# Queries in PSUM banks of their own, squares summed by TensorE, and two heads' logits side by side in banks shared with the transposes

## The chip, the cores and the metric

The kernel runs as one program on all 8 cores of one Trainium2 chip. The metric is the device time in microseconds of the slowest core.

## The reference

One step of one layer of a streaming encoder, in float32, for 1024 prompt frames and, per running stream, 16 new frames over 1024 cached ones (8 streams).

```python
h = _rmsnorm(x, norm_mix_g)
proj = h @ w_in             # q | k | v | idx_q | idx_k | idx_w | glu | gate_a | gate_c
q, k = _rmsnorm(q, q_norm_g), _rmsnorm(k, k_norm_g); ik = _rmsnorm(ik, idx_k_norm_g)
score = sum over index heads of relu(iq . ik) * iw        # admissible chunks only
_, sel = lax.top_k(score, 256)
p = softmax(q . k[sel] * HEAD_DIM ** -0.5 + rel_bias)     # 8 heads of 64
attn_out = (p @ v[sel]) @ w_attn_out
u = glu_a * sigmoid(glu_b)
c = silu(layernorm(causal depthwise conv, 31 taps (u) + b))
conv_out = c @ w_conv_out
x = x + (sigmoid(gate_a) * attn_out + sigmoid(gate_c) * conv_out) @ w_out
x = x + SwiGLU(_rmsnorm(x, norm_ffn_g))
```

The outputs are x and the new k, v, index keys and last 30 rows of u. D_MODEL is 1024, 8 heads of 64, 512 convolution channels.

## The kernel before

Each core owns 128 prompt frames and one stream's 16 frames (144 columns, `OWN`; 174 with the convolution's history, `EXT`), and computes keys, values and index keys for all 1040 columns. Features lie on the partitions, frames on the columns. x comes in as 8 tiles of 128 features, after the owned columns, which come first in two parts (`X_PARTS`: features tiles 0 to 4 and 5 to 7).

**Order.** `program()` writes one list of steps, which TensorE walks (`PE_STEPS`) and by which ScalarE and VectorE find theirs; all wait for each other by counting semaphores. Each engine executes its own instructions in the order written. The steps are:
- `warm_up`, `norm_own` (mean square of the owned columns, with some matmuls of no use to the result around it, `idle_work`), the GLU products, index queries (`iq`), index weights (`iw`).
- 19 *units*: 0 to 3 are the query tiles (two heads each, 144 columns), 4 to 6 the index keys in three groups of columns, 7 to 18 the key tiles. Units from 4 on take 24 matmuls: weights and x are each split in a high and a low float32r part, and three of four products are summed. Each unit's squares go by ScalarE to a matmul with a matrix of means (`ms`), ScalarE makes the inverse root (`unit_root`), VectorE scales the unit and so empties its bank (`unit_done`). Between unit 4's mean square (`ms` 3 stands there) and unit 5 stand `bias` (the bias rows, one matmul that waits for a VectorE subtraction, `relb_made`), `iw_turn` and `norm` (mean squares of all columns, from `ssum`, which VectorE adds up from ScalarE's squares of the 8 tiles of x, in `x_low`).
- eight `score` steps (index scores of a head) between the key units; those of heads 0, 3 and 6 stand inside a unit, after half of its 8 slices. VectorE and ScalarE search the 256th largest score bit by bit while the units and then the 8 `value` steps run.
- attention: for position p in `ORDER` (0, 1, 2, 3, 4, 5, the stream, 6, 7): `logits`(p) on TensorE into banks 4 and 5; VectorE adds bias and mask, writes them to SBUF and so empties the banks (`biased`, two instructions a head); ScalarE takes the exponential; VectorE normalizes; TensorE transposes in `turn`(p) into banks 6 and 7, two steps later; ScalarE copies the lower half (`pt_low`), VectorE the upper (`pt_high`); after every second head comes the product with V (`pv`). Gates (`gate`, products of 8 matmuls) fill the steps, two each up to step 4 and then one. VectorE also does three convolution taps in each step, and in step 4 in their place the tie search of the streaming rows (`exclude(1)`).
- the rest of the convolution, the three products of the mixer, the FFN.

**Banks.** `job_banks()` gives products a bank in turn out of banks 0 to 3 (0 to 2 for units, whose mean squares go to bank 3). `begin` waits until the product that had the bank before has been emptied. Banks 4 to 7 belong to the other steps: `norm` uses 4 to 6, `norm_own`, the index weights and the bias rows bank 7.

**Logits.** For a head, `qz[:, u]` holds its 64 rows of queries and zeros in the other 64, so that the matmul runs over all 128 partitions, which are two heads' keys. Each float32 matmul is two records of MATMUL in the trace.

Of the kernel before, what the change touches and what calls it, by code (L numbers as in the profile page):

```python
# [34 lines left out]
KD = D // P  # L35
# [25 lines left out]
FAR = NP - NEAR  # L61
CONV_DVE = 2
WARM_UP = 17
KEEP_AWAKE = (4, 6)
LOW_AT = 6
HALF = 16
LS = PAST + QS
# [123 lines left out]
RING = 4  # L191


def job_banks():

    bank, before, last, turn = {}, {}, {}, 0
    for s in JOBS:
        ring = RING - 1 if s[0] in ("unit", "ms") or s in [("value", t) for t in range(3)] else RING
        if s[0] == "ms":
            b = RING - 1  # L200
        else:
            b, turn = turn % ring, turn % ring + 1
        bank[s], before[s], last[b] = b, last.get(b), s
    return bank, before
# [86 lines left out]
def build(nc, A, O):  # L291
    with ExitStack() as ctx:
# [88 lines left out]

        o = o_v
        esq, o = place(KD * EXT, o).rearrange("p (k t) -> p k t", k=KD), o + KD * EXT
        esum, o = place(2 * EXT, o).rearrange("p (e t) -> p e t", e=2), o + 352
        ssum, o = place(T, o), o + T
        erow, o = place(T, o), o + T
        brow, o = place(RN, o), o + RN
# [53 lines left out]
        gates, xown = own_tiles(2 * KD, o), own_tiles(KD, o + 2 * KD * OWN)  # L441
        attn = place(HP * OWN, o + 3 * KD * OWN).rearrange("p (c t) -> p c t", c=HP)
        assert o + (3 * KD + HP) * OWN <= o_kvh + KV_SLOTS * W

        own = slice(NP - P, T)
        ext = slice(T - EXT, T)
# [6 lines left out]
        def tok(t, n=P):  # L453
            return slice(t * n, t * n + n)
# [119 lines left out]
        def _(pe):  # L574
# [44 lines left out]
            def norm_own():  # L619

                pe.wait_ge(S("ones_made"), 3)
                for e in range(2):
                    pe.wait_ge(S("esq_summed"), e + 1)
                    l = mm(bank(7, EXT), ones_d, esum[:, e], start=e == 0, stop=e == 1)
                    if e:
                        l.then_inc(S("own_ms_made"), 1)
                    idle_work(KEEP_AWAKE[e])

            def norm():

                pe.wait_ge(S("xsq_summed"), KD - 1)
                for g, (o, w) in enumerate(GROUPS):
                    if g == NG - 1:
                        token_norms(bank(4 + g))
                    mm(bank(4 + g, w), ones_d, ssum[:, o:o + w]).then_inc(S("ms_made"), 1)
# [24 lines left out]
            def unit(u):  # L660

                kind, c, g = UNITS[u]
                if kind == "q":
                    product(("unit", u), h_own)
                    return
                n = 0 if kind == "ik" else 1 + c
                pe.wait_ge(S("kv_split"), n + 1)
                o, w = GROUPS[g]
                dst = begin(("unit", u))[:, 0:w]
                hi, lo = kvhi[:, KV_SLOT[n]], kvlo[:, KV_SLOT[n]]  # L670
                for k in range(KD):
                    if u == U_IK:
                        pe.wait_ge(S("h_split"), k + 1)
                    h = 3 * (u - U_K - 1)
                    if k == KD // 2 and h in INSIDE:
                        head_score(h)
                    r = slice(o, o + w)
                    mm(dst, hi[:, k], hhi[:, k, r], start=k == 0, stop=False)  # L678
                    mm(dst, hi[:, k], hlo[:, k, r], start=False, stop=False)  # L679
                    l = mm(dst, lo[:, k], hhi[:, k, r], start=False, stop=k == KD - 1)  # L680
                l.then_inc(S("job_done"), 1)
# [75 lines left out]

            def logits(p):
                u = ORDER[p]
                if p == 0:  # L760
                    pe.wait_ge(S("score_s_made"), 1)
                    pe.wait_ge(S("q_made"), 4 * HP)
                    pe.wait_ge(S("k_made"), len(UNITS) - U_IK)
                else:
                    pe.wait_ge(S("biased"), p)
                if u == H:
                    pe.wait_ge(S("kc_in"), 16)
                for o in range(0, NP, 512):
                    if u < H:
                        l = mm(bank(4, w=2)[:, o:o + 512], qz[:, u], kt[:, u // 2, o:o + 512])  # L770
                    else:
                        for c in range(HP):
                            l = mm(bank(4, w=2)[32 * c:32 * c + 32, o:o + 512], q_s[:, c], kct[:, c, o:o + 512])
                l.then_inc(S("logits_done"), 1)

            def logits_new():

# [4 lines left out]

            def turn(p):

                if p:
                    pe.wait_ge(S("pt_low"), p)
                    pe.wait_ge(S("pt_high"), p)
                pe.wait_ge(S("p_made"), p + 1)
                for k in range(KD):
                    l = nc.tensor.transpose(bank(6, w=2)[:, tok(k)], lp[p % 3][:, tok(k)], ident)  # L790
                l.then_inc(S("turned"), 1)

            def turn_new():
# [141 lines left out]
        def _(act):  # L935
# [163 lines left out]
            for step in STEPS[STEPS.index(("gate", 0)):]:  # L1099
# [9 lines left out]
                elif kind == "turn":  # L1109
                    act.wait_ge(S("turned"), i + 1)  # L1110
                    if i >= 4:
                        act.wait_ge(S("job_done"), JOB[consumer(i - 4)] + 1)
                    ac(pt[i % 4][:, 0:4], bank(6).rearrange("p (k q) -> p k q", k=4), ACT.Copy).then_inc(S("pt_low"), 1)
                elif kind == "turn_new":
                    ac(p_new[0:QS], done(step)[0:QS, 0:P], ACT.Copy).then_inc(S("p_new"), 1)
                elif kind == "pv":
# [34 lines left out]
        def _(dve):  # L1151
# [10 lines left out]
            ve.memset(eps, EPS).then_inc(S("ones_made"), 1)  # L1162
            ve.memset(ones_d, 1.0 / D).then_inc(S("ones_made"), 1)
            ve.memset(ones_c, 1.0 / CH).then_inc(S("ones_made"), 1)
            for e, (k0, k1) in enumerate(X_PARTS):
                dve.wait_ge(S("esq_made"), e + 1)
                ve.tensor_reduce(esum[:, e], esq[:, k0:k1].rearrange("p k t -> p t k"), AX.X, ALU.add)\
                    .then_inc(S("esq_summed"), 1)

            ve.memset(half_thr, 0.5)  # L1170
            ve.memset(half_bias, float(LS - 2 * TOPK + 1))
# [24 lines left out]
            def x_low(k):  # L1196
# [7 lines left out]
                if 0 < k < KD - 1:  # L1204
# [2 lines left out]
                ve.scalar_tensor_tensor(hlo[:, k], x[:, k], col("g_mix", k), hhi[:, k].bitcast(F32), ALU.mult, ALU.subtract)\  # L1207
                    .then_inc(S("h_split"), 1)
                if k == KD - 1:
                    add_squares()  # L1210

            def index_query(c):
# [60 lines left out]
            unit_done(0)  # L1273
            convolve(4)
            x_low(7)
            unit_done(1)
            unit_done(2)
            convolve(6)

            dve.wait_ge(S("bias_in"), 48)  # L1280
# [118 lines left out]
            def biased(p):  # L1399
# [6 lines left out]
                    dve.wait_ge(S("mask_made"), 1)  # L1406
                    dve.wait_ge(S("job_done"), JOB["value_s", 0] + 1)
                if u < H:
                    ch.link(bias_min(e[:, 0:FAR], bank(4, w=2)[:, 0:FAR], score[:, 0:FAR], 3e38, nmx_far[:, v]))
                    dve.wait_ge(S("near_made"), u + 1)  # L1410
                    bias_min(e[:, FAR:NP], bank(4, w=2)[:, FAR:NP], near_m[u % 2], nmx_far[:, v], nmx[:, v])\
                        .then_inc(S("biased"), 1)
                else:
                    dve.wait_ge(S("bias_s_made"), 1)
                    ch.link(bias_min(e[:, 0:PAST], bank(4, w=2), score_s[:, 0:PAST], 3e38, nmx_far[:, v]))
                    src = done(("logits_new", 0))
                    bias_min(e[:, PAST:LS], src[:, 0:QS], score_s[:, PAST:LS], nmx_far[:, v], nmx[:, v])\
                        .then_inc(S("biased"), 1)
# [22 lines left out]
            for step in STEPS:  # L1441
# [13 lines left out]
                elif kind == "turn":  # L1455
# [2 lines left out]
                    dve.wait_ge(S("turned"), i + 1)  # L1458
                    if i >= 4:
                        dve.wait_ge(S("job_done"), JOB[consumer(i - 4)] + 1)  # L1460
                    ve.tensor_copy(pt[i % 4][:, 4:8], bank(7).rearrange("p (k q) -> p k q", k=4)).then_inc(S("pt_high"), 1)
                elif kind == "conv_sum":
                    src = done(step)
                    ch.wait()
# [206 lines left out]
```

## Time and profile before

| | us |
|---|---|
| median of 3 runs | 445.45 |
| the three runs | 429.81, 445.45, 446.66 |
| the profiled execution | 427.78 |
| its slowest core, first to last instruction | 426.0 |
| spans of the 8 cores | 422.9 to 426.0 |
| TensorE busy | 413.4 (97%) |
| VectorE busy | 235.0 (55%) |
| ScalarE busy | 180.9 (42%) |
| GpSimd busy | 94.1 (22%) |
| DMA, share of 16 engines | 60.3% |

The trace is of the slowest core, core 2. A share of busy time is a mean over stages; 1.8 us of the profiled execution lie outside the span.

### The profile page before, as it was taken

The page shows a single profiled execution, that of the slowest core. Times are in us where ns is not written, and L with a number is a line of the kernel's source. Part 1 is how long each engine was busy: PE and PEld are TensorE (multiplying, and loading weights), DVE is VectorE, ACT ScalarE, POOL GpSimd, SP SyncE. Part 2 cuts the span into 40 slices and gives each one's busy share as a digit, 9 for nine tenths or more (in the row PEclk, how much of TensorE's full clock was granted, in tenths as well). Part 3 has the DMA queues.
Part 4 walks back from the last instruction along what each step waited for, and adds up shares of the span by engine and source line. Part 5 has one row for each costly group of instructions (what it writes and reads, how often), then busy time and mean ns, then how long its engine had stood idle before and what let it go on. Part 6 is the DMA issues. An engine that isn't in the chain of part 4 may idle for free.

```text
span 426.0 us, 7452 instructions; the slowest of 8 cores (422.9 to 426.0 us)
## 1 busy us (share of the span) xinstructions
PE 413.4 (97%) x2925; PEld 382.0 (90%) x2925; DVE 235.0 (55%) x512; ACT 180.9 (42%) x356; POOL 94.1 (22%) x164
## 2 busy tenths in 40 slices
PE   6999979999999999999999999999999999999997
PEld 6999979889789888878896788999999999999997
DVE  1467867987599889999789741533222222220000
ACT  2457654464349699699952347412100000000000
POOL 1011002111458888865413000000000000000000
PEclk9799989999999999999999999999999999999999
DMA  7999944401301300108999952778778888776882
GB/s 185 315 292 297 319 166 148 149 5 45 98 3 49 101 0 0 52 0 238 327 337 294 141 182 63 252 265 266 263 275 262 275 265 274 265 239 189 268 269 77
DMA packets 28489, 79.98 MB, mean 188 GB/s; under 512 B 4400, under 2 KB 10648, under 8 KB 28200
## 3 DMA queue, kind: packets, MB, share of 16 engines
q1 hardware_dynamic: 28456, 79.52, 60.3%
q8 instruction: 23, 0.38, 0.4%
q14 instruction: 10, 0.08, 0.1%
HBM read 76.59 MB, written 2.91 MB: 187 GB/s over the span
## 4 chain that ended last, share of the span: by engine, by line
PE 83%; DVE 10%; ACT 3%; issue 2%; DMA 2%; SPq 0%; DVEq 0%; ACTq 0%
PE ps L596 20%; PE ps L849 20%; PE ps L862 10%; PE ps L744 4%; PE ps L745 3%; PE ps L743 3%; PE ps L678 3%; PE ps L680 3%; PE ps L679 3%; PE ps L770 3%; PE ps L714 2%; DVE buf L1156 2%; DMA buf<-in_x 2%; PE ps L695 2%; PE ps L790 1%
## 5 line engine op out<-in xcount | busy, mean ns | idle before, releaser
L596 PEld LDWEIGHTS ps<-buf,buf 128*128 128x128 f32 x768 | 99.4, 190 | 4.8 <-issue 4.6
L596 PE MATMUL ps<-buf,buf 128*128 128x144 f32 (+1 forms) x768 | 100.8, 290 | 0.2 <-DVE buf L1475 0.2
L849 PE MATMUL ps<-buf,buf 128*128 128x144 f32 x704 | 86.6, 286 | 0.0
L849 PEld LDWEIGHTS ps<-buf,buf 128*128 128x128 f32 x704 | 86.4, 190 | 0.0
L678 PE MATMUL ps<-buf,buf 128*128 128x346 f32 (+1 forms) x120 | 41.6, 346 | 2.9 <-issue 2.3
L1291 DVE TENSOR_SCALAR_CACHE_REDUCE buf<-buf,buf 128x1024 uint8<-128x1024 f32 (+1 forms) x34 | 43.4, 1277 | 0.9
L862 PE MATMUL ps<-buf,buf 128*128 128x144 f32 x352 | 43.3, 286 | 0.0
L862 PEld LDWEIGHTS ps<-buf,buf 128*128 128x128 f32 x352 | 43.2, 190 | 0.0
L1038 ACT ACTIVATE buf<-buf,buf 128x1040 uint8<-128x1040 f32 x32 | 37.0, 1156 | 6.7 <-DVE buf L1313 3.4
L680 PE MATMUL ps<-buf,buf 128*128 128x346 f32 (+1 forms) x120 | 39.2, 327 | 0.0
L679 PE MATMUL ps<-buf,buf 128*128 128x346 f32 (+1 forms) x120 | 39.2, 326 | 0.0
L1147 ACT ACTIVATE buf<-buf 128x144 f32<-128x144 f32 x22 | 7.1, 322 | 73.9 <-DVE buf L1502 73.8
L1542 POOL TENSOR_TENSOR buf<-buf,buf 128x174 f32<-128x174 f32 x60 | 33.7, 561 | 5.0
L1541 POOL TENSOR_SCALAR buf<-buf,buf 128x174 f32<-128x174 f32 x60 | 31.9, 532 | 4.4
L678 PEld LDWEIGHTS ps<-buf,buf 128*128 128x128 f32 x120 | 23.2, 193 | 4.7 <-issue 3.6
L1505 DVE TENSOR_TENSOR buf<-ps,buf 128x144 f32<-128x144 f32 x22 | 6.8, 308 | 35.5 <-PE ps L849 35.5
L743 PE MATMUL ps<-buf,buf 128*128 128x512 f32 x64 | 25.6, 400 | 0.0
L744 PE MATMUL ps<-buf,buf 128*128 128x512 f32 x64 | 25.4, 397 | 0.0
L745 PE MATMUL ps<-buf,buf 128*128 128x512 f32 x64 | 25.1, 392 | 0.0
L1511 DVE TENSOR_TENSOR buf<-ps,buf 128x144 f32<-128x144 f32 x8 | 2.5, 308 | 40.3 <-PE ps L862 40.3
L1555 POOL TENSOR_TENSOR buf<-buf,buf 128x346 f32<-128x346 f32 (+1 forms) x15 | 15.5, 1033 | 39.9 <-ACT buf L977 39.7
L679 PEld LDWEIGHTS ps<-buf,buf 128*128 128x128 f32 x120 | 23.1, 193 | 1.1
(173 smaller groups left out, 568.5 us busy)
## 6 DMA issues: line engine op xcount, KB each, us to landing
buf<-in_w_main SPq DMA_DIRECT2D x92, 512.0 KB, 5.3
buf<-in_w_down SPq DMA_DIRECT2D x16, 512.0 KB, 6.4
buf<-in_w_kv SPq DMA_DIRECT2D x9, 512.0 KB, 8.4
buf<-in_x SPq DMA_DIRECT2D x8, 433.0 KB, 10.5
buf<-in_w_down SPq DMA_DIRECT2D x8, 384.0 KB, 4.6
buf<-in_cache_k SPq DMA_DIRECT2D x1, 2048.0 KB, 16.1
buf<-in_cache_v SPq DMA_DIRECT2D x1, 2048.0 KB, 21.7
bias_scr<-buf SPq DMA_DIRECT2D x1, 1536.0 KB, 6.0
```

Source lines behind the costliest of these rows:

```text
L596: l = mm(dst, w[:, k0 + k], v, start=k == 0, stop=k == len(src) - 1)
L678: mm(dst, hi[:, k], hhi[:, k, r], start=k == 0, stop=False)
L679: mm(dst, hi[:, k], hlo[:, k, r], start=False, stop=False)
L680: l = mm(dst, lo[:, k], hhi[:, k, r], start=False, stop=k == KD - 1)
L743: mm(dst, hhi[:, k, r], kvhi[:, s, k], start=k == 0, stop=False)
L744: mm(dst, hhi[:, k, r], kvlo[:, s, k], start=False, stop=False)
L745: l = mm(dst, hlo[:, k, r], kvhi[:, s, k], start=False, stop=k == KD - 1)
L849: l = mm(dst, tile(step)[:, k], h2[:, k], start=k == 0, stop=k == KD - 1)
L862: l = mm(dst, tile(step, i)[:, k - k0], hid[:, k], start=k == 0, stop=k == FT - 1)
L1038: ch.link(ac(hit_stream, keys, ACT.Sign, bias=half_thr, accum_out=half_sum))
L1291: ch.link(ve.tensor_scalar(hit, sc, t, None, op, ALU.add, accum_out=n))
L1542: l = gp.tensor_tensor(acc[:, j], tap, acc[:, j], ALU.add)
```

## The change

Four edits:
1. `norm_own`: VectorE's two sums over the feature tiles go. TensorE takes the sum itself, with 8 matmuls over the squares in place of 2 over partial sums, and the filler behind them is 5 matmuls in place of 4 and 6.
2. Units 1 and 2 (query tiles) get banks 4 and 5, with nothing to wait for. The other products move up in the turn of banks 0 to 3 (unit 4 had unit 1's bank and now has that of index query 0). VectorE evicts units 1 and 2 inside `x_low(7)`, ahead of the last sum of squares and no longer behind it. `norm` waits for all queries' evictions.
3. The score of head 0 stands before the last slice of its unit and no longer before the fifth.
4. In attention, two heads' logits are made in one step, from 64 rows each, with the heads alternating, into banks 4-5 and 6-7; the steps of the odd heads up to 7 are empty on TensorE. Even positions use banks 4-5 and odd ones 6-7, for logits and for transposes alike (`logit_bank`). So a turn waits for the eviction of the position two later (`biased`, p + 3), and a pair of logits waits for the copies of the transposes up to p - 2.

```diff
-KEEP_AWAKE = (4, 6)
+KEEP_AWAKE = 5
+ASIDE_BANKS = {("unit", 1): 4, ("unit", 2): 5}
...
     for s in JOBS:
+        if s in ASIDE_BANKS:
+            bank[s], before[s] = ASIDE_BANKS[s], None
+            continue
...
+        def logit_bank(p):
+            return bank(6 if p % 2 else 4, w=2)
...
             def norm_own():
                 pe.wait_ge(S("ones_made"), 3)
-                for e in range(2):
-                    pe.wait_ge(S("esq_summed"), e + 1)
-                    l = mm(bank(7, EXT), ones_d, esum[:, e], start=e == 0, stop=e == 1)
-                    if e:
-                        l.then_inc(S("own_ms_made"), 1)
-                    idle_work(KEEP_AWAKE[e])
+                for e, (k0, k1) in enumerate(X_PARTS):
+                    pe.wait_ge(S("esq_made"), e + 1)
+                    for k in range(k0, k1):
+                        l = mm(bank(7, EXT), ones_d, esq[:, k], start=k == 0, stop=k == KD - 1)
+                l.then_inc(S("own_ms_made"), 1)
+                idle_work(KEEP_AWAKE)
             def norm():
                 pe.wait_ge(S("xsq_summed"), KD - 1)
+                pe.wait_ge(S("q_made"), 4 * 3)
...
-                    if k == KD // 2 and h in INSIDE:
+                    if k == (KD // 2 if h else KD - 1) and h in INSIDE:
                         head_score(h)
...
             def logits(p):
                 u = ORDER[p]
+                if u % 2 and u < H:
+                    return
...
+                if p > 2:
+                    pe.wait_ge(S("pt_low"), p - 2)
+                    pe.wait_ge(S("pt_high"), p - 2)
...
-                        l = mm(bank(4, w=2)[:, o:o + 512], qz[:, u], kt[:, u // 2, o:o + 512])
+                        for e in range(2):
+                            l = mm(logit_bank(p + e)[:, o:o + 512], qz[half(e), u + e], kt[half(e), u // 2, o:o + 512])
+                            if o:
+                                l.then_inc(S("logits_done"), 1)
...
             def turn(p):
-                if p:
-                    pe.wait_ge(S("pt_low"), p)
-                    pe.wait_ge(S("pt_high"), p)
+                pe.wait_ge(S("biased"), min(p + 3, ATT))
+                if p > 1:
+                    pe.wait_ge(S("pt_low"), p - 1)
+                    pe.wait_ge(S("pt_high"), p - 1)
                 pe.wait_ge(S("p_made"), p + 1)
                 for k in range(KD):
-                    l = nc.tensor.transpose(bank(6, w=2)[:, tok(k)], lp[p % 3][:, tok(k)], ident)
+                    l = nc.tensor.transpose(logit_bank(p)[:, tok(k)], lp[p % 3][:, tok(k)], ident)
...
-            for e, (k0, k1) in enumerate(X_PARTS):
-                dve.wait_ge(S("esq_made"), e + 1)
-                ve.tensor_reduce(esum[:, e], esq[:, k0:k1].rearrange("p k t -> p t k"), AX.X, ALU.add)\
-                    .then_inc(S("esq_summed"), 1)
...
                 if k == KD - 1:
+                    unit_done(1)
+                    unit_done(2)
                     add_squares()
...
             x_low(7)
-            unit_done(1)
-            unit_done(2)
             convolve(6)
```

The evictions (`biased`, `pt_low`, `pt_high`) read from `logit_bank` in the same way.

## Rows read from the trace of the kernel before

**Rows 1.** Windows: stretch, TensorE, its loads, VectorE, ScalarE, GpSimd busy; clock; DMA share, GB/s.

```profile
16.00:18.00 2.00, 2.00 (x12) 2.00 (x12) 1.97 (x7) 1.98 (x2) 0.00 (x0) 0.75 1.01 327
16.00:44.00 28.00, 28.00 (x199) 27.75 (x199) 17.73 (x36) 16.39 (x22) 3.04 (x8) 0.98 0.97 302
...
58.00:60.00 2.00, 2.00 (x9) 2.00 (x8) 1.97 (x8) 0.00 (x0) 0.00 (x0) 0.50 0.36 143
```

**Rows 2.** Timelines at the start: start us, duration, engine, line; idle before and releaser.

```profile
8.03 1.68 ACT L1003 ACTIVATE buf<-buf 128x870 f32<-128x870 f32 x2 [6.01 <-DMA buf<-in_x]
8.99 2.35 DVE L1167 TENSOR_REDUCE buf<-buf 128x174 f32<-128x870 f32 x2 [7.81 <-ACT buf L1003]
10.83 0.92 PE L624 MATMUL ps<-buf,buf 128*128 128x174 f32 x2 [2.92 <-DVE buf L1167]
...
13.83 2.76 PE L617 MATMUL ps<-buf,buf 128*128 128x128 f32 x12
...
16.39 27.24 PE L596 MATMUL ps<-buf,buf 128*128 128x174 f32 x192
```

**Rows 3.** Timeline of TensorE: units 4, 5 and 6, bias, head score 0.

```profile
56.77 0.40 PE L678 MATMUL ps<-buf,buf 128*128 128x348 f32 x1 [2.30 <-issue]
...
62.55 0.91 PE L606 MATMUL ps<-buf,buf 32*128 32x384 f32 x2
...
67.23 0.58 PE L678 MATMUL ps<-buf,buf 128*128 128x346 f32 x1
...
71.63 0.59 PE L678 MATMUL ps<-buf,buf 128*128 128x346 f32 x1
...
83.73 1.16 PE L714 MATMUL ps<-buf,buf 128*128 128x512 f32 x4 [1.02 <-DVE buf L1156]
```

**Rows 4.** Timeline of TensorE, transposes of turn 3.

```profile
230.46 1.06 PE L790 MATMUL ps<-buf,buf 128*128 128x128 f32 x8 [0.69 <-issue]
```

**Rows 5.** DMA issued from 40.05 to 41 us (x, tile 7): size, us to landing.

```profile
buf<-in_x SPq DMA_DIRECT2D x1, 433.0 KB, 10.8
```

**Rows 6.** Timelines of ScalarE and VectorE, 50 to 61 us.

```profile
50.97 1.07 ACT L958 ACTIVATE buf<-buf 128x1040 f32<-128x1040 f32 x1
...
54.38 1.23 DVE L1202 TENSOR_TENSOR buf<-buf,buf 128x1040 f32<-128x1040 f32 x1
...
57.34 1.03 DVE L1246 SCALAR_TENSOR_TENSOR buf<-ps,buf,buf 64x128 f32<-64x128 f32 x4 [0.67 <-ACT buf L993]
...
60.27 0.27 DVE L1281 TENSOR_TENSOR buf<-buf,buf 32x128 f32<-32x128 f32 x1
```

**Rows 7.** The chain that ended last, attention: start us, us on the chain, what.

```profile
191.23 1.96 PE ps L596 x16
...
217.49 1.73 PE ps L770 x4
...
231.82 1.92 PE ps L773 x16
...
236.82 1.90 PE ps L805 x32
...
242.59 0.87 PE ps L790 x8
...
250.14 1.09 PE ps L790 x8
```

**Rows 8.** Timeline of ScalarE, step 3 of attention.

```profile
214.44 0.60 ACT L1113 ACTIVATE buf<-ps 128x512 f32<-128x512 f32 x1
214.92 1.16 ACT L1096 ACTIVATE buf<-buf,buf 128x1024 f32<-128x1024 f32 x1
```

**Rows 9.** Timeline of VectorE: evictions of heads 4 and 5, copy of turn 3.

```profile
219.25 0.96 DVE L1397 CUSTOM_DVE_ANT_0 buf<-ps,buf 128x768 f32<-128x768 f32 x1 [1.03 <-PE ps L770]
...
230.28 0.95 DVE L1397 CUSTOM_DVE_ANT_0 buf<-ps,buf 128x768 f32<-128x768 f32 x1
...
234.39 0.68 DVE L1461 COPY buf<-ps 128x512 f32<-128x512 f32 x1
```

More of the change, by code:

```diff
@@ L383, in build @@
         esq, o = place(KD * EXT, o).rearrange("p (k t) -> p k t", k=KD), o + KD * EXT
-        esum, o = place(2 * EXT, o).rearrange("p (e t) -> p e t", e=2), o + 352
+        o += 352
         ssum, o = place(T, o), o + T
@@ L769, in logits @@
                     if u < H:
-                        l = mm(bank(4, w=2)[:, o:o + 512], qz[:, u], kt[:, u // 2, o:o + 512])
+                        for e in range(2):
+                            l = mm(logit_bank(p + e)[:, o:o + 512], qz[half(e), u + e], kt[half(e), u // 2, o:o + 512])
+                            if o:
+                                l.then_inc(S("logits_done"), 1)
                     else:
                         for c in range(HP):
-                            l = mm(bank(4, w=2)[32 * c:32 * c + 32, o:o + 512], q_s[:, c], kct[:, c, o:o + 512])
-                l.then_inc(S("logits_done"), 1)
+                            l = mm(logit_bank(p)[32 * c:32 * c + 32, o:o + 512], q_s[:, c], kct[:, c, o:o + 512])
+                if u == H:
+                    l.then_inc(S("logits_done"), 1)
             def logits_new():
@@ L1112, in _ @@
                         act.wait_ge(S("job_done"), JOB[consumer(i - 4)] + 1)
-                    ac(pt[i % 4][:, 0:4], bank(6).rearrange("p (k q) -> p k q", k=4), ACT.Copy).then_inc(S("pt_low"), 1)
+                    ac(pt[i % 4][:, 0:4], logit_bank(i)[:, 0:512].rearrange("p (k q) -> p k q", k=4), ACT.Copy).then_inc(S("pt_low"), 1)
                 elif kind == "turn_new":
@@ L1408, in biased @@
                 if u < H:
-                    ch.link(bias_min(e[:, 0:FAR], bank(4, w=2)[:, 0:FAR], score[:, 0:FAR], 3e38, nmx_far[:, v]))
+                    ch.link(bias_min(e[:, 0:FAR], logit_bank(p)[:, 0:FAR], score[:, 0:FAR], 3e38, nmx_far[:, v]))
                     dve.wait_ge(S("near_made"), u + 1)
-                    bias_min(e[:, FAR:NP], bank(4, w=2)[:, FAR:NP], near_m[u % 2], nmx_far[:, v], nmx[:, v])\
+                    bias_min(e[:, FAR:NP], logit_bank(p)[:, FAR:NP], near_m[u % 2], nmx_far[:, v], nmx[:, v])\
                         .then_inc(S("biased"), 1)
@@ L1460, in _ @@
                         dve.wait_ge(S("job_done"), JOB[consumer(i - 4)] + 1)
-                    ve.tensor_copy(pt[i % 4][:, 4:8], bank(7).rearrange("p (k q) -> p k q", k=4)).then_inc(S("pt_high"), 1)
+                    ve.tensor_copy(pt[i % 4][:, 4:8], logit_bank(i)[:, 512:1024].rearrange("p (k q) -> p k q", k=4)).then_inc(S("pt_high"), 1)
                 elif kind == "conv_sum":
```

## Prediction

> **What bounds the kernel now.** I read stages by window first, then the idle time that stands before TensorE's instructions, then, for each such idle, the other engines' timelines. TensorE is busy for 413.4 of 426.0 us, so most of a saving would come through if nothing else turned late. The reader is to see that its idle time sits in a few places, and which engine ends it. At the start it idles 2.92 us for the two sums of squares, and its clock reads 0.75 over 16 to 18 us, that is half (1.2 of 2.4 GHz) until about 17 [rows 1, 2]. At 54.5 it idles 2.30 us before the first key unit; afterwards the clock is at half (58 to 60). At 83.7 it idles 1.02 us before the first head's score [rows 1, 3]. Until then the DMA is full: 0.97 of its time over 16 to 44, at 302 GB/s [rows 1]. In attention (191 to 258) it hardly idles, 0.69 us before the transposes of turn 3 [rows 4], but ScalarE and VectorE are close behind it.
>
> **Start, esq by TensorE.** The two reductions (2.35 us busy) go; the squares end at 8.03 + 1.68 = 9.7, the first part at 9.0. Six filler matmuls of 128 columns (12 records) take 2.76 at half clock, so one of 174 columns takes 0.46 x 174/128 = 0.6 there and eight take 5.0, at full clock 2.5: the mean square is ready at 11.5 to 14.0 instead of 13.8, where the filler starts. Idle before it shrinks from 2.92 to 1.1, so I take the full clock. Of the filler, 12 records after the last sum become 10, at full clock 1.1 us. The products begin near 12.7 instead of 16.4 [rows 2]: some 3.7 us earlier, at best.
>
> **What becomes of these 3.7 us.** Nothing, I think. The last tile of x is issued at 40.1 and lands 10.8 later, at 50.9 [rows 5], through a full DMA; issued earlier it waits in the same queue, and the 3% free over 16 to 44 are 0.9 us at most. ScalarE begins on it at 50.97, and only behind it come the squares of query 2 (needed by the mean square that TensorE does before the key unit), the index-query copies and the root of query 2, which releases VectorE at 57.34 [rows 6]. So TensorE, early, waits about 2.3 us at that mean square, till about 53.3.
>
> **Queries 1 and 2 in banks 4 and 5.** Unit 4 no longer waits for VectorE to empty query 1 (2.30 us, and the half clock behind it: unit 4 and its mean square take 62.55 - 56.77 = 5.78, unit 5 takes 71.63 - 67.23 = 4.40, so 1.4 us) [rows 3]. But the next thing in TensorE's order is the bias matmul, which waits for the VectorE subtraction behind query 2's eviction. That eviction starts at 57.34, bound by ScalarE's root; the subtraction is issued 2.9 us later [rows 6]. The change moves the last sum of squares, 1.23 us, in between. So the subtraction moves from 60.3 to 61.5 and is done at 61.8, against 62.55 for the bias matmul now [rows 3, 6]: the gain is 0.8 us, up to 1.7 if x lands 0.9 earlier. Ahead of it TensorE idles some 3 us. The two idles shown, 2.92 and 2.30 us, were both followed by half clock [rows 1 to 3]; this one costs 1.4 (the second) to 3.1 (half of the 6.2 us from 10.8 to 17, the first, at most). The norm's new wait for all queries is covered, since the bias stands behind the same eviction. Unit 5 then starts at 67.23 + (-1.7 to -0.8) + (1.4 to 3.1): -0.3 to +2.3.
>
> **Head score 0 at k = 7.** Three more slices of the unit, nine matmuls, go ahead of it; at 4.40 us for a unit of 24 that is 1.6 us, which covers the 1.02 idle [rows 3]. What waits for the score (ScalarE's relu) had waited anyway. Gain 1.0. Front in all: -1.3 to +1.3, and -1.5 more if the clock stays up; I take 0. The new order of banks 0 to 2 frees each a unit earlier or equally; I cost it at nothing, at worst a second eviction behind (0.6).
>
> **Pairs of logits.** One head takes 1.73 us over 128 rows, half of them zeros [rows 7]. Two matmuls on 64 rows each, into different banks, take between 1.73 for both (they overlap) and 3.46 (they don't). No row shows row halves. Column parts overlap: four heads' quarters take 1.92 for what one whole head takes 1.73, and 32 records on column halves 1.90, against 0.87 for 8 full transposes as wide [rows 7]. I take 1.8 a pair: four pairs save 6.7 us of TensorE's work; without overlap 0.
>
> The Trainium skill, "TensorE: Matmul & The Clock Gate", Part 3 (Packing small matmuls), measured 3.07 times for four row tiles; an estimate at that efficiency (0.77) is 3.46/1.54 = 2.25 us a pair, 0.5 more than the sum takes. Against the change speaks "TensorEngine Tiling (Array Packing)", Key Properties, by which changing the tiling mode drains the engine; by it, too, each pair would be somewhat over 1.73.
>
> **The waits that come with it.** Transposes and logits now share banks 4-5 and 6-7, so I walk TensorE's order with a gate at 1.96, transposes at 0.87, products with V at 1.90 [rows 7].
> - Gate 0, pair 0-1, gates 1 to 4, pair 2-3, gates 5 and 6, turn 0, gates 7 and 8, turn 1 give 214.2, from 191.23 and with 1.8 a pair; the evictions they wait for are all earlier. Now pair 4-5 needs both halves of turn 1 copied out. ScalarE is full until then: its copy of turn 0 is at 214.44, the exponentials of head 3 at 214.92 take 1.16, then come two gates' copies (0.5 together, an estimate from 144 columns against the 512 of that copy) and the copy, 0.6 [rows 8]: 217.1. **Wait 2.9**, and the pair starts where head 4's logits start now, 217.5.
> - Head 4's eviction stays at about 219 [rows 9]. Gates 9, 10, turn 2, pv 0, gate 11 end at 227.5. Turn 3 waited for turn 2's copies; now it needs head 5's eviction. On VectorE this stands behind the whole tie search of the streaming rows and turn 2's copy: 230.28, done at 231.7 [rows 9]. **Wait 4.0** instead of 0.69 [rows 4].
> - The stream's logits started at 231.82. They now need turn 3 copied; the copy follows the normalization and three taps and starts 4.1 us behind head 5's eviction, 234.4, done 235.1 [rows 7, 9]. **Wait 2.5.** So they start at 235.1, 3.3 us late.
> - From there TensorE is the bound again, but one head is missing: stream logits 1.9, gate 12, turn 4, pv 1, pair 6-7, gate 13, turn 5, gate 14 end at 248.7; turn 6 needs the last eviction, 249.1 (wait 0.4); turn 6, pv 2 end at 252.0, where turn 7 stood at 250.14 [rows 7]. **Attention +1.8 us.**
>
> That is at full clock. The waits of 2.9 and of 4.0 plus 2.5 are as long as, or longer than, the two that were followed by half clock. The first makes pair 4-5 slower and with it head 4's eviction and all behind it: +1.3 (1.73 at most, since only the pair is on the path until the tie search). The second slows the stretch from 235 on: 1.4 to 3.1, I take 2.0. Attention +5.1; 0 to 1.7 and 0 to 3.1 for the spells give +1.8 to +6.6. Behind it the stages are unchanged, and TensorE stays their bound.
>
> **Sum.** 0 + 5.1: span 426.0 to 431.1, the profiled execution 427.78 to 432.9 us, 1.2% more. The runs shown fall in two groups, 429.81 and 445.45 to 446.66, and the profiled execution lies 17.7 below their median; the change has no part in that. On the median the forecast is 450.5. Some 2% (9 us) is what a measurement can tell from no change.
>
> **Rivals.**
> 1. *Clock stays up in attention* (20%): +1.8, front -1.5 to 0: about 446.5 on the median, no change. For it: idles under 1.1 us left the clock alone. Against it: both longer ones did not.
> 2. *TensorE's savings come through* (20%): ScalarE's and VectorE's copies come sooner because everything ahead is sooner; -6.7 in attention, and in front the whole 2.3 + 1.4 + 1.0. Whole, -11.4 (434); part, -2 to -8. It decides if pair 4-5 starts before 215 and turn 3 before 229. Against it: VectorE's evictions of heads 4 and 5 stand 11.0 us apart with the tie search between them [rows 9], whatever TensorE saves. I give the whole 8%, the part 12%.
> 3. *Row halves don't overlap* (12%, the change doesn't do what it says): pairs at 3.46. Pair 4-5 ends at 221.7 instead of 218.9, though the first wait shrinks to 0.6 and its clock spell goes; the last pair adds 1.7. Attention +5.5, with one spell +8: 453.5, at the edge of 2%. It decides from about 3 us a pair.
> 4. *The clock falls at every new wait* (10%, slower): in front before the mean square and before the bias, 1.3 and 2.0 more than my zero, in attention 1.8 + 1.7 + 3.1: +9.9, 455.4. It decides once half clock lasts over 5 us after three of the waits.
> My forecast has 38%.
>
> **Range.** Of one group alone the cases span -4 to +9: 441 to 455 on the median. As the median may fall in either group of runs, the range goes from 428 (lower group, -2) to 456. Faster by over 2%: the whole of rival 2, 0.08. Slower by over 2%: rival 4, half of rival 3, some tail of my own, 0.20. Same 0.72.
>
> **What the new profile would show.** TensorE: a first product before 13.5; no idle before unit 4's first matmul but one of 2 to 3 us before query 2's mean square, and 3 us before the bias matmul; none before head score 0; pairs of 8 records in 1.7 to 1.9 us; idle of 2.9 before pair 4-5, 4 before turn 3, 2.5 before the stream's logits; granted clock under 1 near 218 to 222 and 233 to 240. The forecast is wrong if x's last tile lands well before 50, if the copies of turn 1 precede 216, or if the clock reads 1.00 all through attention.

## The result, and the profile after

| | before | changed |
|---|---|---|
| runs, us | 429.81, 445.45, 446.66, 495.86, 429.21, 429.22 | 436.96, 436.25, 436.46, 436.62, 450.38, 435.31 |
| profiled execution: time, span, us | 427.78, 426.0 | 436.96, 435.2 |
| TensorE busy, us | 413.4 | 414.7 |

The changed kernel takes 1.0161 times as long (95% interval 1.0138 to 1.0184): slower, by less than 2%. Ratios here and below leave out the runs that come out some 15 us or more longer, which the kernel before has too, so the two medians (437.63 and 436.54) don't show it. The forecast was +1.2%. The profiled executions differ by more, 9.2 us of span, as that of before was its quickest and that of the changed kernel one of its longest; 1.6% of 429 is 6.9 us.

**Where the 9.2 us of span come from.** The first gate of attention starts at 194.68 and no longer at 191.06 (3.6 us of front). The 191.23 of [rows 7] is the same gate on the chain, which counts it from the end of the matmul ahead; here both starts are those of the timeline, of which this is the row before:

```profile
191.06 2.12 PE L596 MATMUL ps<-buf,buf 128*128 128x144 f32 x16
```

From there to the transposes of turn 7 it is 258.91 - 194.68 = 64.2 us, where it was 250.14 - 191.06 = 59.1 (5.2 us of attention, before rounding 5.15); 0.4 more come at a new wait near the end. The slowest core has the longest attention of the eight: on the other seven it takes 62.5 to 63.7 us, while before it was 59.1 on all eight. The timeline at the start and in front, columns as in [rows 2]:

```profile
5.73 0.93 ACT L1023 ACTIVATE buf<-buf 128x870 f32<-128x870 f32 x1 [3.71 <-DMA buf<-in_x]
...
7.32 2.53 PE L634 MATMUL ps<-buf,buf 128*128 128x174 f32 x16
...
11.34 4.87 PE L605 MATMUL ps<-buf,buf 128*128 128x174 f32 x31 [0.37 <-DVE buf L1209]
...
53.81 0.51 PE L705 MATMUL ps<-buf,buf 128*128 128x144 f32 x2 [1.55 <-ACT buf L1013]
54.06 0.42 PE L688 MATMUL ps<-buf,buf 128*128 128x348 f32 x1
...
61.66 1.61 PE L615 MATMUL ps<-buf,buf 32*128 32x384 f32 x2 [3.27 <-issue]
...
66.13 3.55 PE L651 MATMUL ps<-buf,buf 128*128 128x1 f32 x18
...
70.42 1.00 PE L688 MATMUL ps<-buf,buf 128*128 128x346 f32 x1
...
```

Against [rows 2]: the products start at 11.34 and not at 16.39. Of these 5.05 us, 2.3 come from the data: the first squares start at 5.73 and not at 8.03, since x landed earlier on this core. From the squares to the products it is 5.6 us instead of 8.4, and that is the edit. Against [rows 3]: unit 4 (L688) starts 2.7 us earlier, its idle moved ahead of query 2's mean square (L705). The bias matmul (L615) waits 3.27 us and starts only 0.9 earlier. Then it turns: unit 5 is 3.2 later than 67.23, unit 6 (76.51) 4.9 later than 71.63. Nothing idles in between; the granted clock, the third number from the end of a row of windows (columns as in [rows 1]), says why:

```profile
60.00:62.00 2.00, 0.34 (x1) 0.37 (x2) 1.97 (x8) 0.21 (x1) 0.00 (x0) 0.61 0.00 0
62.00:64.00 2.00, 2.00 (x6) 1.24 (x6) 1.94 (x5) 0.00 (x0) 0.00 (x0) 0.50 0.03 8
...
72.00:74.00 2.00, 2.00 (x8) 2.00 (x8) 1.97 (x5) 0.55 (x3) 1.91 (x4) 0.50 0.28 103
74.00:76.00 2.00, 2.00 (x14) 2.00 (x13) 0.46 (x1) 1.26 (x2) 0.00 (x0) 0.97 1.03 372
```

From 62 to 74 it is half (1.2 of 2.4 GHz); all eight cores show such a stretch there, of 10 to 14 us. From the bias matmul to unit 5 it is 8.76 us instead of 4.68, unit 5 takes 6.09 instead of 4.40: 5.8 us. The bias waits for VectorE, answering to [rows 6]:

```profile
50.83 1.07 ACT L978 ACTIVATE buf<-buf 128x1040 f32<-128x1040 f32 x1 [1.97 <-DMA buf<-in_x]
...
57.20 1.03 DVE L1264 SCALAR_TENSOR_TENSOR buf<-ps,buf,buf 64x128 f32<-64x128 f32 x4 [1.86 <-ACT buf L1013]
58.26 1.24 DVE L1218 TENSOR_TENSOR buf<-buf,buf 128x1040 f32<-128x1040 f32 x1
59.42 1.94 DVE L1200 SCALAR_TENSOR_TENSOR buf<-buf,buf,buf 128x174 f32<-128x174 f32 x6
61.28 0.27 DVE L1297 TENSOR_TENSOR buf<-buf,buf 32x128 f32<-32x128 f32 x1
```

ScalarE starts on the last tile of x 0.14 us earlier (50.97 before), not five. Query 2's eviction (L1264) starts as before; behind it stand now the sum of squares (L1218) and the convolution taps, and then the subtraction (L1297) that the bias matmul needs.

Attention on TensorE, against [rows 4, 7]; pairs are L786, the stream's logits L791, turns L810:

```profile
194.68 2.13 PE L605 MATMUL ps<-buf,buf 128*128 128x144 f32 x16
196.74 1.99 PE L786 MATMUL ps<-buf,buf 64*128 64x512 f32 x8
...
209.48 4.16 PE L605 MATMUL ps<-buf,buf 128*128 128x144 f32 x32 [0.80 <-ACT buf L1122]
...
214.84 4.16 PE L605 MATMUL ps<-buf,buf 128*128 128x144 f32 x32 [0.33 <-ACT buf L1122]
...
220.75 1.99 PE L786 MATMUL ps<-buf,buf 64*128 64x512 f32 x8 [0.88 <-ACT buf L1133]
...
235.32 1.97 PE L810 MATMUL ps<-buf,buf 128*128 128x128 f32 x8 [3.52 <-DVE buf L1413]
238.81 3.64 PE L791 MATMUL ps<-buf,buf 128*32 128x512 f32 x16 [1.52 <-DVE buf L1477]
...
242.46 3.35 PE L605 MATMUL ps<-buf,buf 128*128 128x144 f32 x16
...
258.91 1.09 PE L810 MATMUL ps<-buf,buf 128*128 128x128 f32 x8
```

A pair (8 records on 64 rows, two heads) has its follower start 1.92 us later (198.66), where one head alone took 1.73. The new waits are 0.80 and 0.33 at gates, 0.88 before pair 4-5, 3.52 before turn 3, 1.52 before the stream's logits; the last work before full clock returns is gate 12 at 242.46 (3.35 us instead of 2.23). The windows there:

```profile
220.00:222.00 2.00, 1.25 (x6) 0.78 (x8) 0.61 (x1) 0.62 (x2) 0.00 (x0) 1.00 1.03 375
...
236.00:238.00 2.00, 1.29 (x7) 0.88 (x5) 2.00 (x5) 1.31 (x4) 1.67 (x3) 0.50 1.13 163
...
244.00:246.00 2.00, 2.00 (x16) 2.00 (x15) 1.78 (x7) 1.41 (x3) 0.00 (x0) 0.81 0.70 78
```

The clock stays up at pair 4-5 and is half from about 234.5 to 244.8.

VectorE's evictions of heads 4 and 5, against [rows 9]:

```profile
222.74 0.96 DVE L1413 CUSTOM_DVE_ANT_0 buf<-ps,buf 128x768 f32<-128x768 f32 x1 [2.13 <-PE ps L786]
...
233.78 0.95 DVE L1413 CUSTOM_DVE_ANT_0 buf<-ps,buf 128x768 f32<-128x768 f32 x1
...
237.88 0.68 DVE L1477 COPY buf<-ps 128x512 f32<-128x512 f32 x1
```

They stand 11.0 us apart, as before, with the tie search between them. Turn 3 now stands behind the second, and the stream's logits behind turn 3's copy, 4.1 us later.

### The profile page after: what moved, and what is told of

Same layout as the page of the kernel before. It is cut to its first block, busy times and chain, and to the rows that moved or that the text cites. A ratio compares the mean times of both kernels' runs of the same rounds, so it can differ in the third digit from the quotient of the medians.

```text
span 435.2 us, 7464 instructions; the slowest of 8 cores (431.9 to 435.2 us)
## 1 busy us (share of the span) xinstructions
PE 414.7 (95%) x2927; PEld 381.6 (88%) x2927; DVE 231.3 (53%) x510; ACT 180.9 (42%) x356; POOL 94.7 (22%) x164
## 4 chain that ended last, share of the span: by engine, by line
PE 67%; DVE 12%; ACT 11%; DMA 6%; issue 3%; SPq 0%; DVEq 0%; ACTq 0%
PE ps L869 20%; PE ps L605 11%; PE ps L882 10%; ACT buf L1058 4%; DVE buf L1307 4%; PE ps L688 4%; PE ps L689 4%; PE ps L690 4%; DMA buf<-in_x 3%; DMA buf<-in_w_main 3%; PE ps L705 2%; PE ps L724 2%; PE ps L626 1%; PE ps L825 1%; ACT buf L1059 1%
## 5 line engine op out<-in xcount | busy, mean ns | idle before, releaser
L605 PE MATMUL ps<-buf,buf 128*128 128x144 f32 (+1 forms) x768 | 103.1, 293 | 3.4 <-DMA buf<-in_w_main 1.3
L688 PE MATMUL ps<-buf,buf 128*128 128x346 f32 (+1 forms) x120 | 41.9, 349 | 0.6 <-DVE buf L1269 0.6
L688 PEld LDWEIGHTS ps<-buf,buf 128*128 128x128 f32 x120 | 23.2, 193 | 2.3 <-issue 1.4
```

The costliest lines, as they stand in the source:

```text
L605: l = mm(dst, w[:, k0 + k], v, start=k == 0, stop=k == len(src) - 1)
```

## Experiments

Each ratio is to the kernel before on the same chip. The rows are of the slowest core of that run's profile, unless said otherwise.

### One part at a time

**Squares alone.** Edit 1 of the four on the kernel before.

```diff
-KEEP_AWAKE = (4, 6)
+KEEP_AWAKE = 5
...
-                    l = mm(bank(7, EXT), ones_d, esum[:, e], start=e == 0, stop=e == 1)
...
+                    for k in range(k0, k1):
+                        l = mm(bank(7, EXT), ones_d, esq[:, k], start=k == 0, stop=k == KD - 1)
...
```

> Only TensorE's own sum of the squares (8 matmuls, shorter filler); banks, order and attention as in the kernel before. My theory (x's last tile and ScalarE's work behind it bound the front, whatever TensorE gains at the start): first product 4 to 5 us earlier, all of it lost again in one longer idle of 4 to 5 us around the last query's mean square and the first key unit, the bias matmul where it was or up to 1.5 us late by a longer stretch of half clock; 0 to +2 us (0 to +0.5%). Rival (the start's gain is carried through): -3 us or more, -0.7%.

Measured: 1.0015 (0.999 to 1.004). The early start is absorbed: a new idle ahead of query 2's mean square, and then the old one before unit 4:

```profile
52.83 0.51 PE L695 MATMUL ps<-buf,buf 128*128 128x144 f32 x2 [1.09 <-ACT buf L993]
55.63 0.63 PE L678 MATMUL ps<-buf,buf 128*128 128x348 f32 x1 [2.28 <-issue]
```

**Banks alone.** Edits 2 and 3 (own banks, order on VectorE, place of head score 0) on the kernel before.

```diff
+ASIDE_BANKS = {("unit", 1): 4, ("unit", 2): 5}
...
-                    if k == KD // 2 and h in INSIDE:
+                    if k == (KD // 2 if h else KD - 1) and h in INSIDE:
...
```

> Only queries 1 and 2 in banks 4 and 5 with their evictions ahead of the last sum of squares, and head score 0 in its later place; the start and attention as before. My theory (the wait moves from the first key unit to the bias matmul, and the half clock behind it falls on work that is on the path until unit 5): idle of 3 to 3.5 us before the bias matmul, granted clock near 0.5 for 8 us or more behind it, unit 6 begins 4 to 5 us later than before, score 0's idle gone: +3.5 us (+0.8%). Rival (the earlier start of TensorE is what costs, banks alone gain): -1 to -3 us, with no idle over 1 us before the bias matmul.

Measured: 1.0075 (1.0048 to 1.0102). The whole front loss is here (gate 0 starts at 195.17), with the bias matmul's wait:

```profile
61.71 1.61 PE L612 MATMUL ps<-buf,buf 32*128 32x384 f32 x2 [3.03 <-issue]
...
70.48 1.00 PE L685 MATMUL ps<-buf,buf 128*128 128x346 f32 x1
```

**Front whole** (edits 1 to 3).

```diff
+ASIDE_BANKS = {("unit", 1): 4, ("unit", 2): 5}
...
-KEEP_AWAKE = (4, 6)
+KEEP_AWAKE = 5
...
```

> All of the front (squares, banks, head score 0), attention as in the kernel before. Theory: +3.5 us (+0.8%), as in the changed kernel's trace up to the first gate. Rival (what the front loses is made up by slack before attention, where VectorE's mask ends last): +0 to +1 us.

Measured: 431.62 and 432.35 in the two runs that count, against a mean of 428.5 of before, +0.8%, with no interval. Bias at 61.44 behind 3.29 idle, unit 5 at 70.21: as with the banks alone, so the squares neither help nor hurt here.

**Attention alone** (edit 4).

```diff
+        def logit_bank(p):
+            return bank(6 if p % 2 else 4, w=2)
...
```

> Only the pairs of logits in banks shared with the transposes; the front as in the kernel before. Theory (evictions and copies that now stand before turn 3 and the stream's logits, and the half clock behind them): +5 us (+1.2%), idle of 3.5 to 4 us before turn 3, turn 7 starts 5 us later after the last value product than before. Rival (the delay in attention comes from the late front, and without it the pairs' saving of 6 us comes through): -3 to -6 us.

Measured: 1.0093 (1.0062 to 1.0124). On core 3 (430.4 us of span) gate 0 is at 191.69, turn 7 at 254.51 (62.8 us, with less at half clock than on the slowest core of the whole change), and the waits are the same:

```profile
232.32 1.97 PE L809 MATMUL ps<-buf,buf 128*128 128x128 f32 x8 [3.53 <-DVE buf L1416]
235.82 3.39 PE L790 MATMUL ps<-buf,buf 128*32 128x512 f32 x16 [1.53 <-DVE buf L1480]
```

Banks 0.75% and attention 0.93% add up to 1.68%, against 1.61% of the whole: two separate losses, of 3.2 and 4.0 us by the ratios.

### The front: the idle before the bias, and what follows it

**Filler ahead of the bias's wait**, in the changed kernel.

```diff
+                idle_work(15)
                 pe.wait_ge(S("bias_in"), 48)
                 pe.wait_ge(S("relb_made"), 1)
```

> The changed kernel with 15 matmuls of no use to the result ahead of the bias matmul, in TensorE's 3.3 us of idle time there. Theory (what the front loses is the half clock behind that idle, 5.8 us, on top of 2 us of idle that stay): bias matmul at the same time, granted clock 1.0 from 62 on, unit 6 begins 5 to 6 us earlier than in the changed kernel, whole -5 us against it, so +0.4 to +0.6% against the kernel before. Rival (the clock's loss is made up by slack behind it): within 1 us of the changed kernel, +1.5%.

Measured: 1.007 (1.0038 to 1.0102), so 0.9% less than the whole change. The idle became work, and unit 5 starts 5.2 us sooner:

```profile
56.81 3.51 PE L627 MATMUL ps<-buf,buf 128*128 128x128 f32 x30
...
60.26 0.90 PE L616 MATMUL ps<-buf,buf 32*128 32x384 f32 x2
...
65.25 1.00 PE L689 MATMUL ps<-buf,buf 128*128 128x346 f32 x1
```

Of the 5.2 us, 1.4 are not the filler's: on this core ScalarE starts on x's last tile at 49.42 and not at 50.83, and VectorE's subtraction and the bias matmul move with it. The rest is the clock: from the bias to unit 5 it is 4.99 us instead of 8.76. Gate 0 starts at 189.07, so this front is 2.0 us ahead of the kernel before, where the whole change is 3.6 behind; attention, at 63.9 us, keeps its loss. On two of the eight cores the clock still falls to half from about 64 to 68, on this one although TensorE has been busy since 52.4.

**The same filler behind the wait.** The idle stays; what follows it is now dense.

```diff
                 pe.wait_ge(S("bias_in"), 48)
                 pe.wait_ge(S("relb_made"), 1)
+                idle_work(15)
```

> The changed kernel with 15 filler matmuls (30 records, 128 columns, result unused) just behind the wait of the bias matmul, so the idle of 3.3 us stays and dense work follows it. It is to tell why half clock lasted 12 us there (61.7 to 73.9). My theory: because the work behind it (bias, norm, 18 one-column matmuls) is thin; the same length of idle before unit 4, followed by dense matmuls, left half clock for some 3.5 us. Then the clock is back within about 4 us of filler: filler 61.7 to 67.2 (17 records at 0.23, 13 at 0.117), the thin work at full clock 4.7 to 66.. so unit 5 near 72.0 (now 70.4), unit 6 at 76.4 to 78 (now 76.5): ratio 1.016 to 1.020, though 5 us of work were added. Rival: the spell is 12 us long whatever follows the idle: filler 6.9 us, bias at 68.6, unit 5 near 76, unit 6 near 81.5, ratio 1.027.

Measured: 1.0185 (1.0168 to 1.0202). Timeline and a window of TensorE:

```profile
61.06 6.43 PE L627 MATMUL ps<-buf,buf 128*128 128x128 f32 x30 [3.32 <-DVE buf L1298]
67.42 0.91 PE L616 MATMUL ps<-buf,buf 32*128 32x384 f32 x2
...
72.10 0.58 PE L689 MATMUL ps<-buf,buf 128*128 128x346 f32 x1
...
76.49 0.59 PE L689 MATMUL ps<-buf,buf 128*128 128x346 f32 x1
```

```profile
66.00:68.00 2.00, 2.00 (x11) 1.73 (x11) 0.00 (x0) 0.00 (x0) 0.00 (x0) 0.75 0.00 0
```

The same idle is in front, but full clock returns at about 67. From the bias to unit 5 it is 4.68 us, the figure of before, and unit 6 starts at 76.49, where the changed kernel has it at 76.51, though 6.4 us of useless work stand ahead. The other cores agree: the half clock lasts 3 to 7 us on five of the eight and doesn't come on three, against 10 to 14 on all eight of the changed kernel. So the 12 us at half clock belong to the work that follows the idle and not to the idle's length alone; the rival (12 us whatever follows) falls.

**Bias subtraction first on VectorE**, in the front alone (edits 1 to 3, attention as before): `bias_rows()` is the subtraction, moved ahead of the sum of squares, and query 2's eviction comes behind that sum.

```diff
...
                     unit_done(1)
-                    unit_done(2)
-                    add_squares()
+                    bias_rows()
+                    add_squares()
+                    unit_done(2)
...
```

> The front of the change (squares, banks, head score 0), attention as before, and the bias subtraction and the last sum of squares done by VectorE ahead of query 2's eviction. Theory (the queries' own banks gain once no wait of VectorE's order takes their place): no idle over 0.5 us before the bias matmul, clock stays at 1.0, unit 5 begins at about 63 instead of 67.2 in the kernel before: -3.5 us against that (-0.8%). Rival (the front is bound by the tail of ScalarE's and VectorE's chain to head score 0, not by these waits): idle of 3 us shows up before head score 0 or the mean squares, 0 to -1 us.

Measured: 0.9901 (0.9879 to 0.9923), faster than both kernels.

```profile
57.04 0.91 PE L612 MATMUL ps<-buf,buf 32*128 32x384 f32 x2
...
61.89 1.00 PE L685 MATMUL ps<-buf,buf 128*128 128x346 f32 x1
```

The bias follows unit 4 with no idle, and unit 5 starts 5.3 us ahead of before's. The subtraction and the last sum of squares moved together, so which of the two moves counts for how much isn't shown; the subtraction is the one that the bias matmul had waited for.

**The same without the squares** (edits 2 and 3 with the early bias).

```diff
-KEEP_AWAKE = 5
+KEEP_AWAKE = (4, 6)
```

> e8 without TensorE's sum of the squares: own banks, head score 0 later, bias subtraction early, the start as in the kernel before. Theory (x's last tile bounds the front whatever the start does): the same as e8 within 1 us, -0.8 to -1.0%. Rival (with the bias out of the way the start's gain of 4 to 5 us comes through): -0.2% or less, so that the squares are most of e8's gain.

Measured: 0.9857 (0.984 to 0.9875). Its start waits 3.16 us for VectorE's sums, yet it takes 423.7 us, where the one with the squares took 423.4 on another chip. Against the kernel before, each on its own chip, it is even 0.4% better (the intervals don't overlap), so whether the squares cost a little stays open. That they gain nothing is shown, as in the first experiment.

**The whole change with the early bias.** Added to the changed kernel:

```diff
...
                     unit_done(1)
-                    unit_done(2)
-                    add_squares()
+                    bias_rows()
+                    add_squares()
+                    unit_done(2)
...
```

> The whole change, with the bias subtraction and the last sum of squares ahead of query 2's eviction. Theory (front and attention add up, as e2 and e4 did): the front's -1.0% of e8 and attention's +0.9% of e4, so within 0.3% of the kernel before, and 7 us faster than the changed kernel. Rival (what the front gains ScalarE's queue takes back before pair 4-5, since it is full until then): the wait before pair 4-5 grows from 0.9 to 3 us or more, +0.5 to +0.8% against the kernel before.

Measured: 0.9994 (0.9979 to 1.0009): what the front gives, attention takes. Gate 0 is at 188.05, turn 7 at 251.68. The waits before pair 4-5 and turn 3 don't grow when attention begins 6.6 us sooner; the one before the stream's logits does, as turn 3 runs at full clock and ends sooner:

```profile
214.13 1.99 PE L786 MATMUL ps<-buf,buf 64*128 64x512 f32 x8 [0.88 <-ACT buf L1133]
...
228.69 1.10 PE L810 MATMUL ps<-buf,buf 128*128 128x128 f32 x8 [3.52 <-DVE buf L1416]
232.18 3.64 PE L791 MATMUL ps<-buf,buf 128*32 128x512 f32 x16 [2.39 <-DVE buf L1480]
```

### Attention: who is late, and what the clock costs

**Filler before turn 3**, 16 matmuls into the bank that the stream's logits use next; changed kernel otherwise.

```diff
+                if p == 3:
+                    dst = begin(("logits_new", 0))
+                    for _ in range(16):
+                        mm(dst[:, 0:P], ones_d, ones_c)
                 pe.wait_ge(S("biased"), min(p + 3, ATT))
```

> The changed kernel with 16 matmuls of no use to the result ahead of turn 3, in its 3.5 us of idle time, in a bank of the ring that is free then. Theory (the half clock behind that idle costs on the path from the stream's logits on, the idle itself is VectorE's): turn 3 at the same time, the stream's logits too, but in 1.9 us instead of 3.4 and gate 12 in 2.0 instead of 3.2: -2.5 us, so +1.0 to +1.1% against the kernel before. Rival (the idle of 1.5 to 2.5 us before the stream's logits alone makes the clock fall): no change, +1.6%.

Measured: 1.0175 (1.0152 to 1.0199), no gain. Turn 3 runs at full clock, ends sooner, and the next wait grows to 2.40. The clock falls there (on three of the eight cores it doesn't, but the slowest sets the time):

```profile
235.91 1.09 PE L814 MATMUL ps<-buf,buf 128*128 128x128 f32 x8
239.40 3.50 PE L791 MATMUL ps<-buf,buf 128*32 128x512 f32 x16 [2.40 <-DVE buf L1481]
```

**Filler before both waits** (16 and 11 matmuls).

```diff
+                if p == 3:
+                    fill(16)
...
+                if u == H:
+                    fill(11)
```

> The changed kernel with fillers in both idle stretches of TensorE in attention: 16 matmuls before turn 3, 11 before the stream's logits (2.4 us of idle in e6). Theory (half clock costs some 2.5 us there, and in e6 it only fell one wait later): granted clock 1.0 from 230 to 250, the stream's logits in 1.9 us and gate 12 in 2.0, turn 7 about 62 us after gate 0 instead of 64.2: -2 to -2.5 us against the changed kernel, +1.1% against the kernel before. Rival (the clock isn't what matters here, as e6's time suggests): no change, +1.6%.

Measured: 1.0123 (1.0108 to 1.0138). The clock reads 1.00 from 234 on; from gate 0 to turn 7 it is 257.09 - 195.61 = 61.5 us:

```profile
239.85 1.93 PE L798 MATMUL ps<-buf,buf 128*32 128x512 f32 x16
```

So of attention's 5.2 us on the slowest core, 2.8 are half clock and 2.4 the waits less what the pairs save. The ratio moves by less, 0.4% or 1.6 us, in keeping with the other cores, whose attention was 62.5 to 63.7 us and is 61.1 to 61.6.

**No tie search** on the streaming rows: a multiplication by zero stands in its place, so those rows' selection is left out. Changed kernel otherwise.

```diff
-                        exclude(1)
+                        ve.tensor_scalar(score_s, score_s, 0.0, None, ALU.mult).then_inc(S("mask_made"), 1)
```

> The changed kernel without the tie search of the streaming rows in step 4 (left out of the computation: the streaming rows' selection mask; a multiplication by zero stands in its place). Theory (turn 3's wait is this search, 8 us of VectorE between the evictions of heads 4 and 5): the wait before turn 3 is gone or under 0.5 us, the clock stays up in attention, -7 us against the changed kernel. Rival (the sharing of banks holds TensorE by copies and evictions whatever stands between them): idle of 2 us or more before turn 3 remains, -2 us.

Measured: one run, 428.4 us, the median of before on that chip. Turn 3 follows gate 11 with no idle, and gate 0 to turn 7 takes 56.2 us, 2.9 less than before:

```profile
231.49 1.04 PE L810 MATMUL ps<-buf,buf 128*128 128x128 f32 x8
233.50 1.92 PE L791 MATMUL ps<-buf,buf 128*32 128x512 f32 x16 [0.98 <-DVE buf L1477]
```

It is VectorE's tie search that the bank sharing put onto the path. The pairs do save TensorE's time (four pairs at 1.92 for eight heads at 1.73 are 6.2 us less); only this order hands it back. The kernel before wasn't run without the search, so how much of the 2.9 us it would have gained too isn't known; its idle before turn 3 was 0.69 us [rows 4].

## Why the prediction was right, and which term was off

The sign and size were right (+1.2% forecast, +1.6% measured), and so was the mechanism, a wait moved to a later step with half clock behind it, in front and in attention. One term was mis-sized by some 3 us, the half clock behind the bias; the others are off by 2 at most. The nearness is in part luck: 5.1 us were forecast, the ratio says 6.9 and the two profiles 9.2 (432.9 forecast for the profiled execution, 436.96 measured), and the front, put at nothing, is 3.6 of that. The 450.5 on the median was missed (436.54): it stood on 445.45, the median of three runs of before, which three more took to 437.63.

- **Start.** Products at 11.34, forecast "before 13.5"; on this core that is luck by 2.3 us, as x landed earlier. The edit itself gives 2.8 us (forecast 3.7), and three of the eight cores start at 14.4 to 16.1. That nothing comes of it is right: ScalarE starts on the last tile of x at 50.83 (forecast landing 50.9), and the squares alone measure 1.0015. The idle ahead of query 2's mean square is 1.55 (and 0.75 ahead of another), forecast 2 to 3.
- **Own banks.** Unit 4 gains 2.7, the bias matmul only 0.9 (forecast 0.8), after 3.27 us idle (forecast 3). The step held, with the sum of squares in the way as foreseen.
- **The half clock behind the bias is the step that failed**: "this one costs 1.4 (the second) to 3.1". It cost 5.8. I priced the spell by the two of the old trace [rows 1 to 3] as if the idle alone set its length. Both stood before dense matmuls. This one stands before the bias, the norm and 18 one-column matmuls, and with dense filler in between, after the same idle, full clock was back in 6 us and the thin work (few or single columns) ran at its old 4.68. That puts unit 5 at +3.2 (forecast -0.3 to +2.3) and the front at +3.6 (forecast 0, range -1.3 to +1.3), with head score 0's wait regained as foreseen.
- **Pairs.** Forecast 1.8, measured 1.92. The estimate from "TensorE: Matmul & The Clock Gate", Part 3 (Packing small matmuls), of the Trainium skill was 2.25, and the trace comes out below it, so two row halves overlap better here than at its efficiency. By "TensorEngine Tiling (Array Packing)", Key Properties, of the Trainium skill a change of tiling mode drains the engine; that each pair is somewhat over 1.73 agrees with the direction, but no run here separates the mode switch from the rest.
- **Wait before pair 4-5.** Forecast 2.9, with a first half-clock spell of 1.3 behind it. Measured 0.88, with 1.13 already spent at two gates whose banks ScalarE's copies (L1122) free late. I had walked the gates with nothing to wait for. The pair starts 26.1 us behind gate 0, forecast 25.9: ScalarE sets the time, but the idle comes in three pieces, none over 0.9, and the clock stayed up. The spell's 1.3 should have been 0.
- **Turn 3** 3.5 (forecast 4.0), **stream's logits** 1.5 (forecast 2.5), and half clock from there on, 2.8 by the filler experiment (forecast 2.0). Without any half clock attention is at +2.4, forecast +1.8. In all +5.2, forecast +5.1: near because the spell that didn't come (1.3) made up for the two small sizes, which is luck. Two slips in the walk moved nothing, as evictions set both starts: by its own terms turn 3's wait is 4.2 (231.7 - 227.5), and gate 14 ends at 248.3, not 248.7.
- **Rivals.** *Clock stays up in attention*: no, though at the first wait it did. *TensorE's savings come through*: no, by its own test, as turn 3 starts 40.6 us after gate 0 and 229 would be 37.8; without the tie search they do come. *Row halves don't overlap*: no. *The clock falls at every new wait*: only at two places and not at three, though at both for longer than the 5 us from which it was to decide. Its total, +9.9, is near the 9.2 of span here, by other terms.

What stays open: in attention the spell was some 10 us long on the slowest core of the whole change (6 to 9 on the others) and some 3.4 with filler before turn 3, and what follows the wait was not varied there. The early bias was not tried without the queries' own banks; before, the bias matmul had no idle ahead of it [rows 3]. The 0.4 us at the end (an added wait of 0.6 for VectorE's L1491) was not looked into.

## What to carry to other kernels

When an edit frees TensorE from a wait, write down what it waits for next and look at the engine's queue ahead of that: here one subtraction of 0.27 us on VectorE, moved together with the last sum of squares ahead of query 2's eviction, turned +0.75% into -1.4%. Price half clock by the work that stands behind the idle: before dense matmuls it was cheap, before a row of tiny ones it cost 5.8 us, nearly twice the idle itself. Before two steps share banks, put the slowest thing in the reader's queue (here VectorE's tie search of some 8 us) on the path and see whether there is anything to hide it.

## What the runs showed of the hardware

- After idles of the same length the clock came back at different times. 3.27 us idle, then thin work: half until about 74. 3.32 us idle, then filler of 128 columns: half until about 67, and on three of the other cores it read 1.00 throughout (on core 5, 3.33 us idle, the filler took 3.59 us). 2.30 us idle, then unit 4: half until about 61 [rows 1, 3]; on two other cores of the same execution (5 and 6), after 2.28 us idle, it read 1.00 throughout.
- It can fall with no idle right ahead of it. With the early bias and the squares TensorE is busy for every microsecond from 56 to 66, and on three of eight cores the clock drops in or behind the thin work. One core does so without the squares (62.2 to 65.6), two with filler ahead of the bias. By the microsecond, on core 5 of the run with the squares:

```profile
61.00:62.00 1.00, 1.00 (x8) 0.74 (x7) 1.00 (x4) 0.00 (x0) 0.00 (x0) 0.78 0.00 0
62.00:63.00 1.00, 1.00 (x5) 0.76 (x4) 0.97 (x3) 0.00 (x0) 0.00 (x0) 0.50 0.00 0
```

- Idles of 0.80, 0.33 and 0.88 us within 12 us left it at 1.00; one of 2.40 us with filler at full clock right before it was followed by 0.50.
- Two heads' logits on row halves, 8 records of 512 columns, take 1.92 us; one head on all rows, 4 records, 1.73 [rows 7].
